# Per-head norms of a hybrid decoder step on 16 compact rows

## The edit

Two constants, `heads64` and `heads32`, have 1/64 or 1/32 in one column per head of a tile and zeros beside them. `head_mean` cuts 16 columns out of them so that tile i's heads land on their own two (four) of 16 rows; the products of all tiles add up in one bank, and 16 rows by 320 tokens hold the means of all heads. Clamp, root and reciprocal are taken there. `head_spread` brings them back: for each head of a tile a product whose stationary operand is one column of the identity, repeated 64 (32) times, and whose moving operand is the 16 rows; it writes the head's factor to its 64 (32) partitions of the tile's bank. The multiplications read that bank. In MLA projection the three sets lie on rows 0 to 15, 32 to 47 and 64 to 79 of one tile, with one reciprocal for all; the keys are multiplied last, after the rotation. The `mean` products of output (L1310) and the bonus products (L938) stay as they are.

```diff
--- before.py
+++ after.py
@@ -61,6 +61,11 @@
     same = lambda w: (p[:, None] // w == p[None] // w).astype(np.float32)
     add("mean64", same(64) / 64)
     add("mean32", same(32) / 32)
+    for w in (64, 32):
+        n = P // w
+        a = np.zeros((P, 32 - n))
+        a[:, 16 - n:16] = (p[:, None] // w == np.arange(n)[None]) / w
+        add(f"heads{w}", a)
 
     perm = np.zeros((P, P))
     for i in range(P):
@@ -267,6 +272,22 @@
 def bc(ap, n):
 
     return ap.unsqueeze(2).to_broadcast([ap.shape[0], ap.shape[1], n])
+
+
+def head_mean(k, w, i):
+
+    n = P // w
+    return k.const(f"heads{w}")[:, 16 - n - n * i:32 - n - n * i]
+
+
+def head_spread(k, w, i, out, src, base=0):
+
+    n = P // w
+    for a in range(n):
+        h = base + n * i + a
+        ins = k.nc.tensor.matmul(out[w * a:w * a + w, :], k.const("ident", slice(base, base + 16))[:, h:h + 1].to_broadcast([16, w]), src,
+                                 start=True, stop=True)
+    return ins
 
 
 def bcm(ap, n):
@@ -843,6 +864,8 @@
     c3 = lambda a: a.rearrange("p (a b) -> p a b", b=CK)
     FK = k.arena[:, RW["BK"]:RW["BK"] + W]
     complement = k.at(k.arena_size - 104, KT)
+    inv = k.at(RW["TMP"] + 3 * W, T, rows=16)
+    assert RW["TMP"] + 3 * W + T <= k.arena_size - 104
     cols = lambda i: slice(i * T, (i + 1) * T)
...
@@ -855,18 +878,13 @@
             for i in range(KT):
                 ins = v.tensor_tensor_scan(T3[:, cols(i)], k.const("reset"), LW[:, cols(i)], 0.0, ALU.mult, ALU.add)
             ins.then_inc(*vec_did.tick("cum"))
-            for g in range(2):
-                vec.wait_ge(*pe_did.at("norm", 4 * g + 3))
-                v.tensor_scalar(g3(T2)[:, 4 * g:4 * g + 4, :], allbanks[:, 4 * g:4 * g + 4, :], 1e-24 / 64, None, ALU.max)\
-                    .then_inc(*vec_did.tick("clamp", g))
-            for g in range(2):
-                h = slice(4 * g * T, 4 * (g + 1) * T)
-                vec.wait_ge(*act_did.at("root", g))
-                v.reciprocal(T2[:, h], T2[:, h]).then_inc(*vec_did.tick("inv", g))
+            vec.wait_ge(*pe_did.at("norm"))
+            v.tensor_scalar(inv, k.bank(0, T)[0:16, :], 1e-24 / 64, None, ALU.max).then_inc(*vec_did.tick("clamp"))
+            vec.wait_ge(*act_did.at("root"))
+            v.reciprocal(inv, inv).then_inc(*vec_did.tick("inv"))
             for i in range(KT):
-                if i % 4 == 0:
-                    vec.wait_ge(*vec_did.at("inv", i // 4))
-                ins = v.scalar_tensor_tensor(T1[:, cols(i)], K[:, cols(i)], k.param(f"k_k{j}", i), T2[:, cols(i)], ALU.mult, ALU.mult)
+                vec.wait_ge(*pe_did.at("spread", i))
+                ins = v.scalar_tensor_tensor(T1[:, cols(i)], K[:, cols(i)], k.param(f"k_k{j}", i), k.bank(i, T), ALU.mult, ALU.mult)
             ins.then_inc(*vec_did.tick("kk"))
             vec.wait_ge(*vec_did.at("kk"))
             vec.wait_ge(*act_did.at("px"))
@@ -911,10 +929,8 @@
             for i in range(KT):
                 ins = s.activation(FK[:, cols(i)], A[:, cols(i)], ACT.Identity, scale=k.param(f"k_a{j}", i), bias=complement[:, i:i + 1])
             ins.then_inc(*act_did.tick("factor"))
-            for g in range(2):
-                h = slice(4 * g * T, 4 * (g + 1) * T)
-                act.wait_ge(*vec_did.at("clamp", g))
-                s.activation(T2[:, h], T2[:, h], ACT.Sqrt, scale=64.0).then_inc(*act_did.tick("root", g))
+            act.wait_ge(*vec_did.at("clamp"))
+            s.activation(inv, inv, ACT.Sqrt, scale=64.0).then_inc(*act_did.tick("root"))
             act.wait_ge(*pool_did.at("before"))
             s.activation(LW, T4, ACT.Exp, scale=-DECAY).then_inc(*act_did.tick("px"))
             act.wait_ge(*act_did.at("px"))
@@ -930,9 +946,12 @@
         def _(pe):
             for i in range(KT):
                 pe.wait_ge(*act_did.at("sq", i))
-                nc.tensor.matmul(k.bank(i, T), k.const("mean64"), T2[:, i * T:(i + 1) * T], start=True, stop=True)\
-                    .then_inc(*pe_did.tick("norm", i))
-            pe.wait_ge(*vec_did.at("clamp", 1))
+                ins = nc.tensor.matmul(k.bank(0, T)[0:16, :], head_mean(k, 64, i), T2[:, i * T:(i + 1) * T], start=i == 0, stop=i == KT - 1)
+            ins.then_inc(*pe_did.tick("norm"))
+            pe.wait_ge(*vec_did.at("inv"))
+            for i in range(KT):
+                head_spread(k, 64, i, k.bank(i, T), inv).then_inc(*pe_did.tick("spread", i))
+            pe.wait_ge(*vec_did.at("kk"))
             pe.wait_ge(*pool_did.at("rk"))
             for i in range(KT):
                 nc.tensor.matmul(k.bank(i, T), k.const("mean64"), T2[:, i * T:(i + 1) * T], start=True, stop=True)\
@@ -1293,7 +1312,7 @@
     k.panel += 4
     Y, BON, G = (k.at(RW[n], KT, T) for n in ("K", "R", "G"))
...
-    SQ, RS = k.at(RW["AR"], KT, T), k.at(RW["BK"], KT, T)
+    SQ, RS = k.at(RW["AR"], KT, T), k.at(RW["BK"], T, rows=16)
     yh, yl = k.rounded(RW["BK"] + W, KT, T), k.rounded(RW["BK"] + 2 * W, KT, T)
...
@@ -1310,8 +1329,12 @@
                 nc.tensor.matmul(k.bank(i, T), k.const("mean64"), Y[:, i, :], start=True, stop=True).then_inc(*pe_did.tick("mean", i))
             for i in range(KT):
                 pe.wait_ge(*act_did.at("sq", i // 4))
-                nc.tensor.matmul(k.bank(i, T), k.const("mean64"), SQ[:, i, :], start=True, stop=True).then_inc(*pe_did.tick("var", i))
-            pe.wait_ge(*act_did.at("root", 1))
+                ins = nc.tensor.matmul(k.bank(0, T)[0:16, :], head_mean(k, 64, i), SQ[:, i, :], start=i == 0, stop=i == KT - 1)
+            ins.then_inc(*pe_did.tick("var"))
+            pe.wait_ge(*vec_did.at("rs"))
+            for i in range(KT):
+                head_spread(k, 64, i, k.bank(i, T), RS).then_inc(*pe_did.tick("spread", i))
+            pe.wait_ge(*vec_did.at("w", 3))
             out_project_pe(k, pe, split, yh, yl, KT, lambda e, i: e.wait_ge(*vec_did.at("xl", i)))
             ffn.tensor(pe)
 
@@ -1322,9 +1345,8 @@
                 act.wait_ge(*vec_did.at("centred", g))
                 nc.scalar.activation(SQ[:, fs, :], Y[:, fs, :], ACT.Square).then_inc(*act_did.tick("sq", g))
             split.hi(act, 1)
-            for g, fs in halves:
-                act.wait_ge(*pe_did.at("var", 4 * g + 3))
-                nc.scalar.activation(RS[:, fs, :], allbanks[:, fs, :], ACT.Sqrt, bias=k.eps(1)).then_inc(*act_did.tick("root", g))
+            act.wait_ge(*pe_did.at("var"))
+            nc.scalar.activation(RS, k.bank(0, T)[0:16, :], ACT.Sqrt, bias=k.eps(1, slice(0, 16))).then_inc(*act_did.tick("root"))
             split.hi(act, 2)
             round_act(k, act, act_did, pool_did, lambda i: Y[:, i, :], yh, KT, "gated")
             out_project_act(k, act, split, KT, ffn.late)
@@ -1344,12 +1366,12 @@
                 v.tensor_tensor(Y[:, fs, :], Y[:, fs, :], allbanks[:, fs, :], ALU.subtract).then_inc(*vec_did.tick("centred", g))
             for i in range(2):
                 split.lo(vec, i)
+            vec.wait_ge(*act_did.at("root"))
+            v.reciprocal(RS, RS).then_inc(*vec_did.tick("rs"))
             for g, fs in halves:
-                vec.wait_ge(*act_did.at("root", g))
-                v.reciprocal(RS[:, fs, :], RS[:, fs, :]).then_inc(*vec_did.tick("rs", g))
-                vec.wait_ge(*vec_did.at("rs", g))
                 for i in range(4 * g, 4 * g + 4):
-                    v.scalar_tensor_tensor(Y[:, i, :], Y[:, i, :], k.param(f"lnx_w{j}", i), RS[:, i, :], ALU.mult, ALU.mult)\
+                    vec.wait_ge(*pe_did.at("spread", i))
+                    v.scalar_tensor_tensor(Y[:, i, :], Y[:, i, :], k.param(f"lnx_w{j}", i), k.bank(i, T), ALU.mult, ALU.mult)\
                         .then_inc(*vec_did.tick("w", i))
                 for i in range(4 * g, 4 * g + 4):
                     vec.wait_ge(*vec_did.at("w", i))
@@ -1388,13 +1410,11 @@
     CA = k.at(o + 4 * T, 2, T)
     KA = k.at(o + 6 * T, T)
     SQ = k.at(o + 7 * T, KT, T)
-    RQ = k.at(o + 15 * T, KT, T)
-    RP = k.at(o + 23 * T, 4, T)
+    RALL = k.at(o + 15 * T, T, rows=80)
     r3 = k.at(o + 31 * T, 3, T)
     gain = k.at(o + 34 * T, 1)
     assert o + 34 * T + 1 <= ARENA - 2 * SPLIT * C
     SK = k.at(ARENA - 2 * SPLIT * C, KT, TP)
-    RK = k.at(ARENA - 2 * SPLIT * C + 2048, KT, TP)
     xh, xl = k.rounded(o + 15 * T, KT, T), k.rounded(o + 23 * T, KT, T)
     qh, ql = k.rounded(ML["OT"], 4, T), k.rounded(ML["OT"] + 4 * T, 4, T)
     SP4 = k.at(ML["OT"], 4, T)
@@ -1471,19 +1491,31 @@
             pe.wait_ge(*act_did.at("t", len(kinds) - 1))
             pe.wait_ge(*vec_did.at("kpe"))
             for i in range(KT):
-                ins = mm(k.bank(i, T), k.const("mean64"), SQ[:, i, :], start=True, stop=True)
-            ins.then_inc(*pe_did.tick("qstat"))
+                ins = mm(k.bank(4, T)[0:16, :], head_mean(k, 64, i), SQ[:, i, :], start=i == 0, stop=i == KT - 1)
             pe.wait_ge(*act_did.at("sqp"))
-            pe.wait_ge(*act_did.at("rootq"))
             for i in range(4):
```

(58 more changed lines are left out.)

## The program it belongs to

```python
kk = (k * k_k).reshape(hd)                                   # RWKV preparation, 16 heads of 64
kk = kk / jnp.maximum(jnp.linalg.norm(kk, axis=-1, keepdims=True), 1e-12)
...
mean = jnp.mean(y, axis=-1, keepdims=True)                   # RWKV output, per head
var = jnp.mean(jnp.square(y - mean), axis=-1, keepdims=True)
y = (y - mean) * lax.rsqrt(var + RW_LNX_EPS) * lnx_w + lnx_b
...
q_nope = rmsnorm(q[..., :64], qn_norm)                       # MLA projection, 16 heads
q_pe = rope(rmsnorm(q[..., 64:], qr_norm), pos)              # 32 features a head
k_nope = rmsnorm(einsum('...r,rhd->...hd', c, w_uk), kn_norm)
```

## Where the time went without the edit

| | us |
|---|---|
| median of three runs | 2908.47 (2906.17 to 2911.52) |
| the profiled execution | 2908.68 |
| its span in the profile | 2906.9 |
| preparation, first layer (first norm product to L892) | 166.28 to 229.5 |
| output, first layer (first mean to first projection product) | 385.66 to 425.94 |
| MLA projection, from the first head statistic to its end | 789.25 to 844.53 |
| preparation and output, second RWKV layer, begin at | 2374.28 and 2593.88 |

### Its profile

One profiled execution on the slowest core, in us unless ns is written; L12 is line 12 of the kernel. 1 busy time (PEld: TensorE's weight loads), 2 busy tenths in 40 slices (PEclk: granted clock), 3 DMA queues, 4 the chain that ended last, 5 costly groups with the idle time before them and its releaser, 6 DMA issues. The chain is left out here.

```text
span 2906.9 us, 48463 instructions
## 1 busy us (share of the span) xinstructions
PE 2450.1 (84%) x20967; PEld 2207.6 (76%) x20967; DVE 1603.5 (55%) x2377; ACT 1067.2 (37%) x1796; POOL 194.7 (7%) x197
## 2 busy tenths in 40 slices
PE   6948959998736999989998988589997965977999
PEld 5827939998624787779998966179997934967998
DVE  5466465634272677756434845365536547556643
ACT  4432224433312444435424631044433451323532
POOL 0020030000010000000000123400000002021000
PEclk8969979999857999999999966589998987978999
DMA  4210014444101221124443420523442310012442
GB/s 162 102 44 32 7 45 144 145 145 174 49 0 35 75 69 60 54 73 156 149 145 120 146 76 15 202 87 138 152 145 103 131 44 31 4 49 86 147 146 104
DMA packets 44419, 275.67 MB, mean 95 GB/s; under 512 B 5248, under 2 KB 5280, under 8 KB 14128
## 3 DMA queue, kind: packets, MB, share of 16 engines
q1 hardware_dynamic: 43968, 271.95, 26.2%
q0 software_dynamic: 240, 0.64, 0.1%
HBM read 256.33 MB, written 16.24 MB: 94 GB/s over the span
## 5 line engine op out<-in xcount | busy, mean ns | idle before, releaser
L316 PE MATMUL banks<-rounded,rounded 128*128 128x320 f32 x3184 | 1007.4, 316 | 134.8 <-ACT rounded L325 60.9
L317 PE MATMUL banks<-rounded,rounded 128*128 128x320 f32 x3184 | 992.7, 312 | 0.0
L318 PE MATMUL banks<-rounded,rounded 128*128 128x320 f32 x3184 | 992.3, 312 | 0.0
L306 DVE TENSOR_TENSOR rounded<-weight_ring,rounded 128x1024 fp32r<-128x1024 f32 x398 | 487.4, 1228 | 514.8 <-ACT rounded L299 514.4
L316 PEld LDWEIGHTS banks<-rounded,rounded 128*128 128x128 f32 x3184 | 606.5, 190 | 148.3 <-issue 63.0
L317 PEld LDWEIGHTS banks<-rounded,rounded 128*128 128x128 f32 x3184 | 606.7, 191 | 3.8
L318 PEld LDWEIGHTS banks<-rounded,rounded 128*128 128x128 f32 x3184 | 606.2, 190 | 0.0
L299 ACT ACTIVATE rounded<-weight_ring 128x1024 fp32r<-128x1024 f32 x398 | 420.3, 1059 | 407.6 <-PE banks L318 382.4
L1007 PE MATMUL banks<-arena 64*64 64x64 f32 x4032 | 139.7, 222 | 23.8 <-PEq L850 21.3
L1007 PEld LDWEIGHTS banks<-arena 64*64 64x64 f32 x4032 | 129.5, 138 | 30.1 <-issue 28.0
L501 ACT ACTIVATE arena<-banks 128x320 f32<-128x320 f32 x128 | 55.9, 437 | 233.4 <-PE banks L318 233.4
(11 more groups left out here) (375 smaller groups left out, 3185.5 us busy)
## 6 DMA issues: line engine op xcount, KB each, us to landing
weight_ring<-in_panels SPq DMA_DIRECT2D x206, 1024.0 KB, 4.8
arena<-in_pages SPq DMA_DIRECT2D x64, 320.0 KB, 3.4
arena<-in_ssm SPq DMA_DIRECT2D x8, 1024.0 KB, 8.2
out_ssm_sample<-arena SPq DMA_DIRECT2D x8, 1024.0 KB, 5.5
arena<-in_wkv SPq DMA_DIRECT2D x2, 2048.0 KB, 8.9
out_wkv_sample<-arena SPq DMA_DIRECT2D x4, 1024.0 KB, 3.8
consts<-in_consts SPq DMA_DIRECT2D x1, 1675.5 KB, 9.6
residual<-in_x SPq DMA_DIRECT2D x1, 1280.0 KB, 5.5
```

The costliest lines, as they stand in the source:

```text
L306: self.k.nc.vector.tensor_tensor(self.k.w_lo[:, i % SPLIT], self.raw(i), self.k.w_hi[:, i % SPLIT].bitcast(F32), ALU.subtract)\
L316: mm(out, hi, x_hi, start=start, stop=False)
L317: mm(out, hi, x_lo, start=False, stop=False)
L318: return mm(out, lo, x_hi, start=False, stop=stop)
```

## Forecast, written ahead of the run

VectorE's full-width reciprocals, with TensorE standing still, were taken to bound five short stretches. Savings of 17.0 + 20.4 + 9.1 - 0.2 = 46.3 us from the median of 2908.47 gave 2862, range 2838 to 2876.

## Measured

New time over old: 0.9777, so faster.

The changed kernel takes 2840.95 us (median of four runs, 2839.01 to 2845.46) against 2907.32 for the kernel before in the same comparison: ratio 0.9777, 95% interval 0.9764 to 0.9789. The profiled execution has a span of 2838.5 us, 68.4 less than before.

A forecast was written before the change was run, and what follows sets the result against it.

The forecast's parts named there:

- Preparation: RWKV preparation, two layers: norms to last multiplication end at 187.7 instead of 196.14, 8.5 us saved each, 17.0 together.
- At 0.50 throughout: Preparation's eight norm products: all at half clock, taking 8.7 us and ending at 175.0.
- hidden by the norms: Preparation: ScalarE's table load of 1.28 us, ending at 175.05, costs nothing because the norm products still run.
- Output: RWKV output, two layers: last addition ends at 412.7 instead of 422.93, 10.2 us saved each, 20.4 together.
- MLA projection: End of MLA projection, once: ends at 835.4 instead of 844.53, 9.1 us saved, rotary and key statistics at half clock.
- the first rival: All five stretches: 16-column statistics and spreads at full clock, 0.54 a tile, 78 us saved, 2830; chance 0.17, partial cases included.
- the 0.8 for changes of shape: MLA projection's tail: four changes between product shapes at 0.2 us each cost 0.8 us.
- The constants: Start of the kernel: the load of constants grows by 58 columns (30 KB), a loss of 0.2 us.
- the forecast's own range: Whole kernel: 2850 to 2874 us, chance 0.65; the low side has statistics and first tiles at full clock.
- Changes of shape for each half: Spreads: a tile's two halves count as different shapes, 0.2 us per product, 21 of the 46 lost, 2883; chance 0.09.
- queueing halves: Spreads: products on 16 rows don't overlap, 2.16 us a tile, together 16 us slower, 2924; chance 0.05.
- a gain of under 30: Whole path: something else ends just behind (panels, exponentials, POOL), so the path isn't shortened; near 2885, chance 0.04.

The follow-up runs named there:

- out_only: The kernel before with the change in RWKV output alone (both layers): 2881.57 us against 2904.63, ratio 0.9921.
- prep_only: The kernel before with the change in RWKV preparation alone (both layers): 2893.01 us against 2904.63, ratio 0.9955.
- mla_only: The kernel before with the change at the end of MLA projection alone: 2885.37 us against 2904.63, ratio 0.9936.

## Review

### Why the prediction was right or wrong

The sign and the mechanism were right: VectorE's full-width reciprocals were the path, 16 rows of 320 columns cost 2.14 to 2.15, and a pair of spreading products costs one plain product (1.07 a tile measured, 1.08 taken; 8.80 for eight tiles, 8.7 taken). The forecast of 2862 missed 2840.95 by 21 us. In the touched stretches it summed to 46.5 and the traces show 59.6; the other 8.8 of the trace's 68.4 lie in stretches without an edit, and that the result came out at the very edge of the range is in part chance. By its steps:

- **Preparation**, 8.5 forecast, 9.0 measured. Two errors cancelled. "At 0.50 throughout" was wrong for the norms: they ended 6.2 us after their start, not 8.7. But the table load was not "hidden by the norms": with the norms done early, ScalarE's L930 and its table held the root until 8.78 after the start, near the 9.2 I had for another reason. The run with the root moved shows that this hold was real.
- **Output**, 10.2 forecast, 11.7 measured from the squares' end. The variances stayed at 1.00: they ended 2.4 after the squares where I took 3.5, and the reciprocal 5.1 where I took 6.5. In after itself 1.7 a layer was lost ahead of it, in mean products at 0.50 (6.24 us instead of 4.54), so the stage gave 10.0; in out_only it gave all 11.7, while prep_only and mla_only, with the output stage of before, show such a loss in their first layer (6.19 and 6.23). The share of the clock's luck here is as large as the error of the step.
- **MLA projection**, 9.1 forecast, 21.7 measured: the step that failed. "The rotary and key ones follow at once on TensorE, at half clock" gave 15.8 us of statistics; they took 8.0. At 1.00 one after another they would be 10.0 (the first rival's figure); the other 2.0 come from sets that went at once: each writes to its own rows of its own bank, and the query set (L1494) and the rotary set (L1497) start products together (771.99 and 772.00). The tail took 22.1 instead of 26.5, mostly because the permutation raised the clock for the spread behind it (2.6 us at 1.00; twelve tiles in 7.71 where 11.2 were taken), and because the 0.8 for changes of shape hardly shows: eight tiles in fours and pairs took 8.95, eight in pairs 8.80. 7.8 + 4.4 are 12.2 of the 12.6.
- **The constants**, 0.2 of loss: not seen. The start was 1.2 longer in after but 0.4 shorter than before in the run with the early root, which loads the same constants.
- **Untouched stretches**: nothing was forecast; the start and the ways to output gave -3.0, the rest +11.8. No step failed here; the bound of 6 us for what a measurement can tell was too small for single traces.

The mis-sized term was thus the 16-column statistics, whose bounds I had put at the two levels and taken at the low one, or falling to it; for full clock in statistics and first tiles together the forecast's own range had 4 in MLA, where the statistics alone gave 7.8. L2280 was the right row for the spreads and the wrong one for the statistics: both are small products, but L2280 uses 32 rows and the statistics use 128. Of the rivals, the first (full clock) was half right, for the statistics; for the spreads it took a full fill right ahead of them or wide rows, each of which gave it in some stages, and both together gave it in all (4.4 us for eight tiles at 1.00). Changes of shape for each half (1.48 a tile) and queueing halves (2.16) are refuted by 1.07, and a gain of under 30 by the 66.

### What to carry to other kernels

Factors that many rows share belong on one row each: here a reciprocal was paid by the column count, which fell from 2560 to 320, and spreading by TensorE cost one plain product a tile. If TensorE works between waits, look at which products stand around the wait: here products over all 128 rows, useful or not, kept later ones at full clock where products on 16 rows did not, and padding the rows cost nothing but a memset. Judge a change by its own stretches across several kernels before the total: here A lay between 358.6 and 363.5 us and B between 1520.4 and 1530.2, without an edit in either.

### What the runs showed of the hardware that was not expected

- In these runs the clock rose, or stayed up, in products on 128 rows, be they 16, 64 or 128 columns wide; in products on 16 rows, 64 or 128 columns wide, it never rose (8.8 us back to back) and fell where it had been up (after, last spread of MLA projection, back to back: 1.00 up to 795.5, 0.50 from 796). The Trainium skill's "activity releases the throttle" (page "TensorE: Matmul & The Clock Gate", Part 1) does not hold for those on 16 rows; the measurement decides. Where between 16 rows and 128 the line lies, no run here varies: before's L2280, on 32 rows, stayed at 0.50, while in after the products of the RWKV scan on 64 rows (L1111, L1114 and L1120, 64 columns, in turn on the lower and the upper half of the rows) ran at 0.50 from 348.5 to 351.8 us, and the clock was 1.00 from 352 to 355.
- Products on 16 rows and products on 128 rows both overlap in halves of a bank: 32 instructions for eight tiles in 4.53 at 1.00 over 128 rows, 8.80 at 0.50 over 16.
- In the run with the early root ScalarE loaded the table while the activation still waited (load from 171.74, wait until 173.47); in after, with all eight activations of L930 ahead of it, the load began at 175.00, behind them.
